# A hybrid decoder trunk: product order and reading direction chosen per group of output columns

### Which function is being tuned?

```python
h = rmsnorm(x, norm_mix)
parts = jnp.split(h @ w_in, IN_SPLITS, axis=-1)        # u, b_gate, c_gate, q/k/v of 3 groups, 2 gates
branch_a = (b_gate * causal_dwconv(c_gate * u)) @ w_conv_out
branch_b = attend(q, k, v).reshape(n, t, ATT_W) @ w_attn_out
x = x + (sigmoid(g_a) * branch_a + sigmoid(g_b) * branch_b) @ w_out
up, gate = jnp.split(rmsnorm(x, norm_ffn) @ w_ffn_in, 2, axis=-1)
x = x + (silu(causal_dwconv(gate) + ffn_conv_b) * up) @ w_ffn_down
return rmsnorm(x, norm_final)
```

### What does the change do?

The group's number chooses one of the six orders of the three products, and one of the eight ways to give each of them a direction, forwards or backwards. A product reads its rows and writes its accumulator tile in the same direction. The first product that is issued starts the accumulation, and the last one ends it. `first_chunk` stays as it was.

```diff
+from itertools import permutations, product
...
+ORDERS = tuple(permutations(range(3)))
+DIRECTIONS = tuple(product((True, False), repeat=3))
+
+
+def product_order(group):
+
+    return ORDERS[group % 6], DIRECTIONS[(group // 6 + group) % 8]
+
...
-            def backwards(rows):
-
-                return rows[:, ::-1]
+            def direction(rows, back):
+
+                return rows[:, ::-1] if back else rows
...
                     cols = slice(m * P, (m + 1) * P)
-                    out = backwards(acc[:, m, 0:T])
+                    out = acc[:, m, 0:T]
+                    order, back = product_order(group)
                     for k in range(2):
-                        pe.matmul(out, w_hi[:, slot, k, cols], backwards(m_hi[:, kt + k, :]), start=first and k == 0, stop=False)
-                        pe.matmul(out, w_hi[:, slot, k, cols], backwards(m_lo[:, kt + k, :]), start=False, stop=False)
-                        mm = pe.matmul(out, w_lo[:, slot, k, cols], backwards(m_hi[:, kt + k, :]), start=False, stop=last and k == 1)
+                        for n, p in enumerate(order):
+                            w, rows = ((w_hi, m_hi), (w_hi, m_lo), (w_lo, m_hi))[p]
+                            mm = pe.matmul(direction(out, back[p]), w[:, slot, k, cols], direction(rows[:, kt + k, :], back[p]),
+                                           start=first and k == n == 0, stop=last and k == 1 and n == 2)
```

### Where does the old version spend its time?

One profiled execution on the slowest core, in us unless ns is written; L12 is line 12 of the kernel. 1 busy time (PEld: TensorE's weight loads), 2 busy tenths in 40 slices (PEclk: granted clock), 3 DMA queues, 4 the chain that ended last, 5 costly groups with the idle time before them and its releaser, 6 DMA issues.

```text
span 1520.5 us, 31558 instructions
## 1 busy us (share of the span) xinstructions
PE 1503.9 (99%) x12450; PEld 1500.1 (99%) x12450; DVE 895.7 (59%) x1056; ACT 752.0 (49%) x756; POOL 76.2 (5%) x144
## 2 busy tenths in 40 slices
PE   8999999999999999999999999999999999999997
PEld 8999999999999999999999999999999999999996
DVE  7746455656676545666666565664444666556564
ACT  7555555444555344445555444554444554445453
POOL 2000001001221000100000000000000000000000
PEclk9999999999999999999999999999999999999998
DMA  8767666557788866555677776775556666665552
GB/s 276 264 184 257 181 191 220 159 160 200 222 248 250 252 188 181 179 176 173 194 249 250 235 234 211 250 245 189 182 183 181 181 183 180 179 183 191 182 180 99
DMA packets 145160, 308.64 MB, mean 203 GB/s; under 512 B 10112, under 2 KB 10240, under 8 KB 144528
## 3 DMA queue, kind: packets, MB, share of 16 engines
q1 hardware_dynamic: 139120, 268.73, 56.5%
q0 software_dynamic: 5920, 38.12, 7.6%
HBM read 301.39 MB, written 26.38 MB: 216 GB/s over the span
## 4 chain that ended last, share of the span: by engine, by line
PE 96%; DVE 2%; DMA 2%; ACT 0%; issue 0%; SPq 0%; DVEq 0%
PE acc L979 31%; PE acc L978 31%; PE acc L977 31%; DMA raw<-w_in 1%; DVE w_split L587 1%; DMA raw<-w_conv_out 1%; PE side L1070 1%; PE side L1049 1%; ACT w_split L372 0%; DVE yg L954 0%; DVE part L614 0%; PE side L1061 0%; PE side L1122 0%; PE side L1036 0%; DVE r L629 0%
## 5 line engine op out<-in xcount | busy, mean ns | idle before, releaser
L372 ACT ACTIVATE w_split<-raw 128x1024 fp32r<-128x1024 f32 x503 | 595.9, 1190 | 666.3 <-PE acc L979 613.2
L587 DVE TENSOR_TENSOR w_split<-raw,w_split 128x1024 fp32r<-128x1024 f32 x503 | 616.1, 1233 | 518.4 <-ACT w_split L372 512.7
L979 PE MATMUL acc<-h_rows,w_split 128*128 128x264 f32 x2872 | 820.0, 285 | 0.0
L977 PE MATMUL acc<-h_rows,w_split 128*128 128x264 f32 x2872 | 816.5, 284 | 3.2 <-DVE w_split L587 2.7
L978 PE MATMUL acc<-h_rows,w_split 128*128 128x264 f32 x2872 | 817.1, 284 | 0.0
L977 PEld LDWEIGHTS acc<-h_rows,w_split 128*128 128x128 f32 x2872 | 554.4, 193 | 4.6 <-issue 4.1
L979 PEld LDWEIGHTS acc<-h_rows,w_split 128*128 128x128 f32 x2872 | 557.2, 194 | 0.0
L978 PEld LDWEIGHTS acc<-h_rows,w_split 128*128 128x128 f32 x2872 | 555.8, 194 | 0.1
L979 PE MATMUL acc<-f_rows,w_split 128*128 128x264 f32 x704 | 201.0, 286 | 0.0
L978 PE MATMUL acc<-f_rows,w_split 128*128 128x264 f32 x704 | 200.3, 284 | 0.0
L977 PE MATMUL acc<-f_rows,w_split 128*128 128x264 f32 x704 | 199.2, 283 | 0.0
(11 more groups left out here) (187 smaller groups left out, 873.0 us busy)
## 6 DMA issues: line engine op xcount, KB each, us to landing
raw<-w_in SPq DMA_DIRECT2D x183, 512.0 KB, 4.0
raw<-w_ffn_in SPq DMA_DIRECT2D x176, 512.0 KB, 4.3
raw<-w_ffn_down SPq DMA_DIRECT2D x88, 512.0 KB, 3.6
raw<-w_out SPq DMA_DIRECT2D x32, 512.0 KB, 3.8
s_kv<-cache POOLq DMA_DIRECT2D x16, 1020.0 KB, 9.0
raw<-w_conv_out SPq DMA_DIRECT2D x16, 512.0 KB, 5.4
raw<-w_attn_out SPq DMA_DIRECT2D x8, 512.0 KB, 4.1
s_kv<-cache POOLq DMA_DIRECT2D x8, 508.0 KB, 5.6
```

The costliest lines, as they stand in the source:

```text
L372: act.activation(w_hi[:, s % RING], raw[:, s % RING], ACT.Copy).then_inc(hi_ready, 1)
L587: dve.tensor_tensor(w_lo[:, s % RING], raw[:, s % RING], w_hi[:, s % RING].bitcast(F32), ALU.subtract).then_inc(lo_ready, 1)
L977: pe.matmul(out, w_hi[:, slot, k, cols], backwards(m_hi[:, kt + k, :]), start=first and k == 0, stop=False)
L979: mm = pe.matmul(out, w_lo[:, slot, k, cols], backwards(m_hi[:, kt + k, :]), start=False, stop=last and k == 1)
```

### How fast was the old version?

| what | value |
|---|---|
| time, median of 3 runs | 1521.56 us (1519.94 to 1522.97) |
| profiled execution: time | 1522.08 us |
| profiled execution: span | 1520.5 us |
| TensorE busy, matmul / weight load | 1503.9 us (99%) / 1500.1 us (99%) |
| VectorE busy | 895.7 us (59%) |
| ScalarE busy | 752.0 us (49%) |
| matmuls, weight loads | 12450, 12450 |
| mean granted TensorE clock, share of full speed | 0.997 |

### What was expected?

TensorE was taken to bound the kernel; with matmul count and step unchanged, 12,072 x 0 ns left the time of before, 1521.5 us, with 1518.5 to 1527 us as the range.

### What happened to the run time?

The edit cost 0.84% of the run time.

The changed kernel took 1533.33 us (1532.43 to 1535.28, 4 runs) beside 1520.75 us of the kernel before: 12.6 us more, ratio 1.0084 with a 95% interval of 1.0073 to 1.0096. It is slower, outside the range of the prediction.

What follows compares the result with a forecast made beforehand.

Steps and rivals of the forecast that it cites:

- TensorE sets the end: Whole kernel: the last chain is 96% TensorE, so only the number of matmuls or the step between them moves the end.
- The order of the three products costs nothing: All chunks: the order in which the three products are issued should not lengthen the matmul step; 0 ns.
- the sum, 12,072 matmuls x 0 ns: 503 chunks of 24 matmuls: no added time per matmul, so the time of before, 1521.5 us.
- neither the order nor one direction in itself should cost anything: Matmul steps: backward steps of 121.0 and 120.7 ns and a forward 0.12 us were taken as alike; cost 0 ns.
- a step of "0.12 us": First chunk, read forwards: its step was given as 0.12 us, whether weight or row tile changes or stays.
- A mixture stood nowhere in the trace: No row showed a forward product right after a backward one on one accumulator tile; about 6,000 matmuls come after a turn.
- The rival: Turned products wait for accumulator columns just written: 4 ns a turn assumed, 24 us, 1546 us; one chance in six.

### Why was the prediction wrong?

**The main cause.** Reading the rows in a mixture of both directions makes TensorE's step from one matmul to the next longer in most of the patterns, reading them all forwards a little longer, and the kernel is nothing but such steps. With the rows' direction alone changed the kernel took 1533.9 us, as with the whole change (1533.3); with the accumulator's direction alone it took 1521.5 us, beside 1520.2 us before. The 48 of 65 groups of output columns that mix directions carry 11.85 us of the 12.27 us by which the steps of all products grew: 8,976 intervals, 1.3 ns each.

**What held.** TensorE sets the end, and only the number of matmuls or the step between them can move it: the number stayed at 12,450, its busy time grew by 12.4 us and the span by 13.2 us. The order of the three products costs nothing as long as all rows are read one way: the nine groups that stay all backwards take all six orders and change by -0.14 us together. Once directions are mixed it no longer holds: with hi x hi and hi x lo backwards and lo x hi forwards, the one group that issues them in this order steps at 121.1 ns, and five groups with three other orders at 122.2 ns.

**The step that failed** is the sum, 12,072 matmuls x 0 ns: from "neither the order nor one direction in itself should cost anything" it put the mixture of directions at nothing too. The runs showed 1.3 ns a matmul, 11.85 us, in the groups that mix, and 0.4 ns in those that go all forwards on the h and f rows, which most groups read. The step leaned on the first chunk, the only one that read forwards, whose starts are given to 0.01 us: a step of "0.12 us" was put beside 121 ns. The cost to be found, 0.4 ns for all forwards and 0 to 3.4 ns for mixtures, is below that resolution. From the start at 7.26 us to that at 9.81 us the first chunk has 21 steps of 121.4 ns, and with the rows' direction alone changed later in the kernel the same matmuls stepped at 124.2 ns. Over 12,072 matmuls even 0.4 ns is 5 us. Twenty-four matmuls at two digits could not bear a claim of 0.2% (3 us, or 0.25 ns a step). A mixture stood nowhere in the trace, which the prediction said, and still it gave a slower end only about one chance in six.

**The rival was right in sign and wrong in place.** It had each turn wait for accumulator columns that had just been written, 24 us at an assumed 4 ns. Turning the accumulator alone costs nothing (1521.5 us), and a pattern with three turns in each tile's six products, used everywhere, takes 1521.2 us. Another pattern with as many turns, the dear one, hi x lo and lo x hi forwards and then hi x hi backwards, takes 1546.0 us. Turns are not what is paid for. That the assumed 4 ns gave an amount of this size is chance.

**What is paid for** depends on which products go forwards and in which order, on where the rows lie, and on what ran before a group. By place: with the rows 32 bytes further on, at a multiple of 256 bytes, the dear pattern went from 1546.0 to 1556.9 us, while in the changed kernel one group (lo x hi forwards, hi x lo backwards, hi x hi forwards) fell from 123.3 to 120.0 ns. By what ran before: one group with the dear pattern, the rows at the same place, steps at 124.5 ns in the changed kernel and at 123.3 ns in the kernel that uses this pattern throughout. A simple rule, that reads starting or ending on a 64-byte boundary are cheaper, was tried and failed. Which relation of address and direction makes a read dear stays open. No run varied the weight loads, which TensorE makes beside the matmuls all the time (99% busy), so whether the two reads get in each other's way is not shown either.

The Trainium skill, page "TensorE: Matmul & The Clock Gate", section "Step-by-step: what each phase is for", says that "throughput is purely `N cycles`", and puts a fixed 2.5 ns on top; by it the step would be an estimated 264 / 2.4 + 2.5 = 112.5 ns. That sum has a term neither for the weight load that goes with every matmul here nor for a direction. The trace shows 121.1 ns before, and up to 124.5 ns by direction at the same number of columns, with the same weight loads and at the same clock, so columns alone do not settle the step. The Trainium skill, page "SBUF — State Buffer", section "Door 1: The DMA port swizzle", speaks of 16-byte lines, where at least two accesses in a row should hit the same line. Both places that were tried are multiples of 16 bytes, and both directions read each line's four values in a row, so that rule would make no difference here; between the two places the runs show one of 10.9 us.

### What carries over to other kernels?

In a kernel that is 99% matmul, a step must be known to a tenth of a nanosecond before "it is the same" can be said: count matmuls over a long stretch without gaps, or divide the distance of two starts by the number of steps, and never compare starts of neighbours. The direction in which the moving operand is read (here the rows), the order of products read in different directions, and the operand's place in memory are tuning knobs of TensorE's step, worth up to 2.4% here (1556.9 us against 1520.4 us); they are to be measured together, in the whole kernel, since the price of a pattern in one stretch (124.5 ns) was not its price when used throughout (123.3 ns). Where two things turn together, as reading and writing did here, two kernels that turn one each settle at once which of the two is at fault.

### What was not expected of the hardware?

The steps come in levels. Six matmuls, one tile's share of a chunk, take 726.7 ns before; after, of the 42 groups that had no gap, 7 take 726.7 ns, 20 take 733.3, 7 take 740.0, 3 take 746.7, and 5 lie between, to within 0.4 ns. The levels are 6.67 ns apart, which is 16 cycles at 2.4 GHz, the level that the granted clock of 1.00 stands for. With the rows at a multiple of 256 bytes there is one below: five mixed groups at 720 to 721 ns. If that level, about 1.1 ns a step below the kernel before, could be held throughout, 12,072 x 1.1 ns would give some 13 us, an estimate that no run has tried.

Forwards throughout a group costs differently by place as well: 0.4 ns a step on the h and f rows (121.1 to 121.5 ns), 1.8 ns in the one group that reads the t rows so, ahead of the output projection (121.2 to 123.0 ns).
